# Hybrid decoder block on 8 cores: casts of the expert table at an even pace, none beside the first gates, two decodings one round earlier, x narrowed into two tiles

**Trace summary.** How to read it: one execution, slowest core, us unless ns; L and a number is a source line. 1 busy time by engine, 2 the same in 40 slices (tenths; PEclk the granted TensorE clock), 3 DMA queues, 4 the chain that set the end, 5 groups by cost and what they waited for, 6 DMA issues and landing times.

```text
span 2925.2 us, 46345 instructions; the slowest of 8 cores (2894.1 to 2925.2 us)
## 1 busy us (share of the span) xinstructions
PE 2454.2 (84%) x13476; PEld 1207.5 (41%) x13701; DVE 1651.4 (56%) x4789; ACT 899.4 (31%) x1696; POOL 1240.7 (42%) x1137
## 2 busy tenths in 40 slices
PE   3578876775537897789989998998999899999998
PEld 2344433332324343345444444444444444444444
DVE  2348886886637487878477775547777321101011
ACT  2333333332336132333233333323333331211111
POOL 3453545534400054663545545354564433333332
PEclk9888988888769999889999999999999999999999
DMA  9899999985398899987787676767766676766662
GB/s 217 212 135 151 151 140 151 127 136 97 98 198 256 246 215 212 216 237 232 214 252 224 211 221 193 231 191 249 245 207 202 197 223 190 240 202 188 179 208 87
DMA packets 411315, 569.24 MB, mean 195 GB/s; under 512 B 13888, under 2 KB 281920, under 8 KB 399936
## 3 DMA queue, kind: packets, MB, share of 16 engines
q1 hardware_dynamic: 372816, 494.36, 56.1%
q0 software_dynamic: 38256, 71.91, 20.7%
HBM read 538.50 MB, written 166.72 MB: 241 GB/s over the span
## 4 chain that ended last, share of the span: by engine, by line
PE 58%; POOL 11%; DMA 9%; DVE 8%; issue 8%; SPq 4%; ACT 1%; DVEq 0%; POOLq 0%; ACTq 0%
PE pb L550 25%; PE pb L583 24%; DMA gates<-GST 5%; POOL DW L785 4%; PE pb L535 3%; POOL DW L768 2%; PE pr L1275 2%; SPq L372 2%; PE pr L1152 2%; SPq L381 2%; PE pr L1344 2%; POOL DW L775 1%; DMA GT<-gates 1%; DMA STAGE<-w_in 1%; POOL AT L508 1%
## 5 line engine op out<-in xcount | busy, mean ns | idle before, releaser
L508 POOL TENSOR_TENSOR AT<-AT,GT 128x512 bf16<-128x512 bf16 x480 | 613.0, 1280 | 1193.5 <-ACT AT L616 1191.7
L550 PE MATMUL pb<-XNP,UT 128*128 128x512 bf16 x4096 | 992.7, 386 | 0.0
L583 PE MATMUL pb<-VT,AT 128*128 128x512 bf16 x3927 | 943.8, 381 | 52.9 <-DMA VT<-uvb 15.4
L583 PEld LDWEIGHTS pb<-VT,AT 128*128 128x128 bf16 x4096 | 402.6, 98 | 536.6 <-issue 61.0
L694 DVE TENSOR_TENSOR ACC<-pb,ACC 128x512 f32<-128x512 f32 x256 | 175.9, 688 | 761.3 <-PE pb L583 722.0
L616 ACT ACTIVATE AT<-pb 128x512 bf16<-128x512 f32 x512 | 305.7, 597 | 891.1 <-PE pb L550 890.6
L550 PEld LDWEIGHTS pb<-XNP,UT 128*128 128x128 bf16 x4096 | 392.2, 99 | 423.3 <-issue 27.8
L607 ACT ACTIVATE GST<-pb 128x512 bf16<-128x512 f32 x512 | 289.6, 596 | 543.7 <-PE pb L535 454.2
L535 PE MATMUL pb<-OH 128*128 128x128 bf16 x2048 | 191.1, 227 | 130.7 <-ACT GST L607 97.8
L671 DVE TENSOR_TENSOR OH<-IOT,IDXT 128x2048 bf16<-128x2048 bf16 x128 | 181.7, 1419 | 186.3 <-PE pb L535 126.9
L535 PEld LDWEIGHTS pb<-OH 128*128 128x128 bf16 x2048 | 150.3, 100 | 219.4 <-issue 145.8
(11 more groups left out here) (174 smaller groups left out, 2114.4 us busy)
## 6 DMA issues: line engine op xcount, KB each, us to landing
UT<-uvb SPq DMA_DIRECT2D x256, 512.0 KB, 6.3
VT<-uvb SPq DMA_DIRECT2D x64, 2048.0 KB, 13.6
uvb<-uv POOLq DMA_DIRECT2D x64, 1024.0 KB, 34.6
gates<-GST SPq DMA_DIRECT2D x64, 1024.0 KB, 8.9
GT<-gates SPq DMA_DIRECT2D x64, 1024.0 KB, 7.7
XT<-xs SPq DMA_DIRECT2D x32, 512.0 KB, 9.3
scs<-SCS SPq DMA_DIRECT2D x11, 1024.0 KB, 15.1
SC<-scs SPq DMA_DIRECT2D x11, 1024.0 KB, 12.5
```

The costliest lines, as they stand in the source:

```text
L508: g.tensor_tensor(out=a_v, in0=a_v, in1=GT[gg % NG][:, 0:n // 32, (i % 8) * 32:(i % 8) * 32 + 32], op=ALU.mult).then_inc(a_ok, 1)
L550: mm = t.matmul(HB[i % 2][:, 0:n], lhsT=UT[k % NU][:, i % 2, kc * 128:(kc + 1) * 128], rhs=XNP[p % 2][:, 0:PASSES[p], kc * 128:(kc + 1) * ...
L583: mm = t.matmul(VB[out_n % 3][:], lhsT=AT[sv % 2][:, x, blk * 128:(blk + 1) * 128], rhs=VT[w % NV][:, x, :], start=(x == 0), stop=(x == 15))
```

**Starting point.**

- median of 3 runs: 2926.34 us (2924.34 to 3186.12)
- profiled execution, its own time: 2926.78 us
- its span (slowest core): 2925.2 us; cores 2894.1 to 2925.2 us
- TensorE busy: 2454.2 us (84%)
- VectorE busy: 1651.4 us (56%)
- GpSimd busy: 1240.7 us (42%)
- ScalarE busy: 899.4 us (31%)
- chain that ended last: PE 58%, POOL 11%, DMA 9%, DVE 8%, issue 8%

**Reference program.**

```python
def peer(x, wq, subkeys, u_tab, v_tab):            # 8 heads, 128 keys a side, top 16, 16384 experts
    q = jnp.matmul(xt, wq).reshape(T, H, 2, PEER_DQ // 2)
    scores = jnp.einsum('thpc,hpkc->thpk', q, subkeys)
    half_s, half_i = lax.top_k(scores, K)
    cand_s = (half_s[:, :, 0, :, None] + half_s[:, :, 1, None, :]).reshape(T, H, K * K)
    cand_i = (half_i[:, :, 0, :, None] * PEER_NKEYS + half_i[:, :, 1, None, :]).reshape(T, H, K * K)
    top_s, pos = lax.top_k(cand_s, K)
    eidx = jnp.take_along_axis(cand_i, pos, axis=-1)
    gates = jax.nn.softmax(top_s, axis=-1)
    # per token: sum over its experts of gate * gelu(u_e . x) * v_e

def reference(x, ...):
    y = rms_norm(h, norm1_g)
    # r_q, r_k, r_v, r_g, s_q, s_k, s_v = split(y @ w_in); retention -> ret_out; window attention -> swa_out
    h = h + jnp.matmul(concat([ret_out, swa_out]), w_out)
    h = h + peer(rms_norm(h, norm2_g), peer_wq, peer_subkeys, peer_u, peer_v)
    return rms_norm(h, final_g)
```

**Patch.** The casts' pace in the rounds is spread over 16 rounds up to 52, where it was spread over 14 up to 48. GpSimd issues no cast between the rounds and the end of the first pass's gates (it waits for all 128 quads); the rest follow at every seventh slot of pass 0, where it was every fifth. Two decodings (of the blocks b = 1 and b = 3) go from rounds 8 and 13 to rounds 7 and 12. In the prefix, GpSimd narrows x to bf16 into two tiles in turn (XB, and DW1, which is otherwise free there), two chunks ahead of its use. The stores of the first two chunks of gates are issued at the end of the attention's program on SyncE, before it waits for the attention's last stores; the first loads of the experts follow behind both. Helpers that always took the same branch (`by_pool`, `units_of`, `units_ready`) are gone, with no instruction changed by that.

```diff
--- before.py
+++ after.py
@@ -24,9 +24,7 @@
 LOGG = [math.log(1.0 - 2.0 ** (-5.0 - h)) for h in range(4)]
 NP0 = 64
 CAST_PRE = 7
-CAST_OWN = 48
-CAST_GATES = 50
-CAST_ROUNDS = 14
+CAST_OWN = 52
 NBLK = 16
 PASSES = [4, 4, 4, 4]
 P = len(PASSES)
@@ -41,7 +39,7 @@
 U_FROM = 8
 TAKE_AT = [1, 4, 6, 9, 11]
 EXP_AT = [5, 8, 10, 13, 15]
-DECODE_AT = [5, 8, 10, 13, 15]
+DECODE_AT = [5, 7, 10, 12, 15]
 BLOCK = [o - 1 for o in TAKE_AT] + [b for b in range(16) if b + 1 not in TAKE_AT]
 PLACE = [BLOCK.index(b) for b in range(16)]
 RECT = [(0, 1, 16, 0), (1, 1, 8, 16), (2, 2, 8, 24), (4, 4, 4, 40), (8, 8, 1, 56)]
...
@@ -360,6 +347,10 @@
                 e.wait_ge(af_ok, n)
             else:
                 e.wait_ge(a_ok, n - AHEAD)
+
+        def store_gates(e, c):
+            e.wait_ge(g_ev, 8 * (c + 1))
+            e.dma_start(out=g_d[c], in_=GST[c % 2][:].rearrange("p i t -> p (i t)")).then_inc(st_g[c % 2], 16)
 
         def expert_sync(e):
             def load_u(k):
@@ -412,15 +403,12 @@
                 e.wait_ge(t_out, b + 1)
                 e.dma_start(out=out_d[BLOCK[b] * 128:(BLOCK[b] + 1) * 128, :], in_=ACC[:, k, :]).then_inc(st_out[k], 16)
 
-            def store_gates(c):
-                e.wait_ge(g_ev, 8 * (c + 1))
-                e.dma_start(out=g_d[c], in_=GST[c % 2][:].rearrange("p i t -> p (i t)")).then_inc(st_g[c % 2], 16)
-
             un = 0
             for c in range(4 * PASSES[0]):
-                store_gates(c)
                 if c == 0:
                     load_xnt(0)
+                if c >= EARLY // 2:
+                    store_gates(e, c)
                 while un <= c + 1:
                     load_u(un)
                     un += 1
...
@@ -476,12 +464,7 @@
 
         def expert_pool(g, pcnt, casts):
 
-            for u in range(EARLY, 8 * PASSES[0]):
-                if by_pool(u):
-                    g.wait_ge(oh_raw, units_of(True, u) + 1)
-                    g.tensor_tensor(out=OH2[u % 2][:], in0=OH2[u % 2][:], in1=tok(u, 2), op=ALU.mult).then_inc(ohp_ok, 1)
-                if u == 16:
-                    casts_to(g, casts, CAST_GATES)
+            g.wait_ge(g_ev, 32 * PASSES[0])
             dec = iter(())
             for i in range(AHEAD // 2, NSL + 18):
                 for (pp, ss, o) in outs_finished(i - 2):
@@ -495,8 +478,10 @@
                         g.tensor_tensor(out=rstd3[:], in0=rstd3[:], in1=NHALF[:], op=ALU.pow).then_inc(t_rs, 1)
                 if i >= NSL:
                     continue
-                if 18 <= i < 128 and i % 5 == 3:
-                    casts_to(g, casts, min(NP0, CAST_GATES + (i - 18) // 5 + 1))
+                if i < 128 and i % 7 == 2:
+                    if 16 < i < AHEAD:
+                        g.wait_ge(v_mm, (i - 16) // 2)
+                    casts_to(g, casts, min(NP0, CAST_OWN + i // 7 - 1))
                 p, s, j = i // 128, (i // 16) % 8, i % 16
                 n = PASSES[p] * 128
                 gg = i // 8
...
@@ -927,6 +901,10 @@
                 e.wait_ge(st_sc, 16 * stored_scores(o))
             return SCS
 
+        def narrowed(c):
+
+            return DW[1][:, 0:D] if c < NCH and c % 2 == 1 else XB[:]
+
         def attention_sync(e):
             e.dma_start(out=g1t[:], in_=g1).then_inc(ld_g1, 16)
 
@@ -995,6 +973,9 @@
                     e.wait_ge(s_eva, 2 * o)
                     e.wait_ge(s_evd, 2 * o)
                     e.dma_start(out=sc_d[PLACE[b]], in_=SCS[:]).then_inc(st_sc, 16)
+                if o == NBLK:
+                    for x in range(EARLY // 2):
+                        store_gates(e, x)
 
         def attention_pool(g, pcnt, casts):
             g.memset(NHALF[:], -0.5).then_inc(pool_s, 1)
@@ -1003,9 +984,11 @@
             def narrow(c):
 
                 g.wait_ge(ld_x[c % 4], 16 * (c // 4 + 1))
-                if c > 0:
+                if c > NCH:
                     g.wait_ge(xtr_mm, c)
-                g.tensor_copy(out=XB[:], in_=XT[c % 4][:]).then_inc(xb_ok, 1)
+                elif c > 1:
+                    g.wait_ge(xtr_mm, c - 1)
+                g.tensor_copy(out=narrowed(c), in_=XT[c % 4][:]).then_inc(xb_ok, 1)
 
             def load_wq(gr):
                 if gr >= 2:
@@ -1040,12 +1023,14 @@
             g.dma_start(out=DECC[:], in_=decc).then_inc(ld_c2[1], 16)
             g.dma_start(out=IOT2[:], in_=iot2).then_inc(ld_c2[2], 16)
             narrow(0)
+            narrow(1)
             stat(0)
             g.wait_ge(ld_const[4], 16)
             for c in range(NCH):
                 if c in (0, 4, 8):
                     load_wq(c // 4 + 1)
-                narrow(c + 1)
+                if c + 2 <= NCH:
+                    narrow(c + 2)
                 stat(c + 1)
                 g.wait_ge(rope_ok, c + 1)
                 g.tensor_tensor(out=FD[:, 0:256], in0=FD[:, 0:256], in1=FD[:, 256:512], op=ALU.add).then_inc(pool2_s, pcnt.one())
@@ -1116,7 +1101,7 @@
                     g.wait_ge(pool2_s, pcnt.n)
                     g.tensor_tensor(out=rden[:], in0=rden[:], in1=NONE[:].to_broadcast([128, 8]), op=ALU.pow).then_inc(rden_ok, 1)
                     g.wait_ge(rden_ok, o + 1)
-                    casts_to(g, casts, CAST_PRE + (CAST_OWN - CAST_PRE) * min(o + 1, CAST_ROUNDS) // CAST_ROUNDS)
+                    casts_to(g, casts, CAST_PRE + (CAST_OWN - CAST_PRE) * (o + 1) // NBLK)
                 for b in range(PASSES[0] + 1):
                     if o == DECODE_AT[b]:
                         dec = decode(g, pcnt, b)
@@ -1173,7 +1158,7 @@
                 else:
                     t.wait_ge(ptt_d, c - NCH - 1)
                 for kc in range(8):
-                    tr = t.transpose(out=bank[:, kc * 128:(kc + 1) * 128], in_=XB[:, kc * 128:(kc + 1) * 128], identity=identb[:])
+                    tr = t.transpose(out=bank[:, kc * 128:(kc + 1) * 128], in_=narrowed(c)[:, kc * 128:(kc + 1) * 128], identity=identb[:])
                 tr.then_inc(xtr_mm, 1)
 
             def key_transpose(c):
```

More of the change, by code:

```diff
@@ L124, in stored_scores @@
     return sum(1 for x in range(1, o) if x not in TAKE_AT)
[L127 to L134, removed]
 def keys_in(o):
@@ L351, in build @@
         tr_mm, idxt_ok, oh_ok, gm, g_ev = sem("tr_mm"), sem("idxt_ok"), sem("oh_ok"), sem("gm"), sem("g_ev")
-        oh_raw, ohp_ok = sem("oh_raw"), sem("ohp_ok")
         t_ss, t_rs, t_out = sem("t_ss"), sem("t_rs"), sem("t_out")
@@ L459, in expert_sync @@
                 if chunk < 64 and i - 2 >= quad_slot(8 * chunk + 7):
-                    store_gates(chunk)
+                    store_gates(e, chunk)
                     chunk += 1
@@ L528, in quad @@
             u = g // 4
-            if g % 4 == 0:
-                units_ready(t, u + 1)
+            t.wait_ge(oh_ok, u + 1)
             if g >= 2:
@@ L598, in idx_evict @@
             if b >= 2:
-                units_ready(a, 8 * (b - 1))
+                a.wait_ge(oh_ok, 8 * (b - 1))
             a.activation(out=IDXT[b % 2][:], in_=PT[:, 0:384], func=AF.Copy).then_inc(idxt_ok, 1)
@@ L655, in tok @@
             return IDXT[(u // 8) % 2][:, c:c + 16].rearrange("p (a w) -> p a w", w=2).unsqueeze(2).to_broadcast([128, 8, 128, 2])
[L657 to L661, removed]
         def unit(v, stp, u):
@@ L673, in unit @@
             yield
[L674 to L677, removed]
+            v.tensor_tensor(out=OH1[u % 2][:], in0=io, in1=tok(u, 0), op=ALU.is_equal).then_inc(dve_s, stp.one())
             yield
-            if not by_pool(u):
-                v.wait_ge(dve_s, made)
-                v.tensor_tensor(out=OH2[u % 2][:], in0=OH2[u % 2][:], in1=tok(u, 2), op=ALU.mult).then_inc(oh_ok, 1)
+            v.wait_ge(dve_s, made)
+            v.tensor_tensor(out=OH2[u % 2][:], in0=OH2[u % 2][:], in1=tok(u, 2), op=ALU.mult).then_inc(oh_ok, 1)
             yield
```

**Estimate beforehand.** The prediction took the bound to differ by stage: store waits beside casts in the gates, decoding stops in the rounds. Terms 39 - 8 + 24 + 7 + 7 = 69 us saved, 2926 - 69 = 2857 us, range 2820 to 2893 us.

**After the run.** New time over old: 0.9779, so faster.

| | before | after |
|---|---|---|
| median | 2926.08 us (10 runs) | 2871.51 us (10 runs) |
| ratio, 95% interval | | 0.9779 (0.9734 to 0.9823) |
| profiled execution | 2926.78 us | 2840.68 us |
| spans of the 8 cores | 2894.1 to 2925.2 us | 2809.1 to 2839.1 us |

In 2 of the 10 executions of either kernel the cores of one die or both ran at a lower clock: the medians count these, while the ratios and the scatter given here leave them out and compare the others. By the ratio the kernel is 2.2% faster, about 65 us, and its interval, worth 52 to 78 us, does not settle whether it is more than 2%; the medians are 54.6 us apart.

A forecast was written before the change was run, and what follows sets the result against it.

The forecast's parts named there:

- The gates' stage: Gates of the first pass: without casts, two store waits shrink to about 15 and 12 us, 39 us saved.
- The GT loads: GT loads on the chain: the next cast now falls beside them, 8 us lost.
- The rounds: Rounds with a decoding: moved one round earlier, it is over before HIF is reached; 12 us each, two rounds, 24 us.
- The prefix: Prefix: narrowing x stands between VectorE's and TensorE's work in each chunk; an estimated 7 us saved.
- Pass 0: Pass 0: casts at every seventh slot instead of every fifth ease TensorE's and DMA's load, 7 us saved.
- that same rival: Casts run into rounds 14 and 15, backlog fills the gates' start, late casts delay pass 0 loads; 2930 us, no separate chance.

**Why the prediction was right, and where its terms were off.**

The kernel's median was 2871.5 us instead of 2926.1 us, and the ratio of the comparable executions 0.9779 (0.9734 to 0.9823), worth 65 us; 2857 us had been forecast, with 2820 to 2893 us as the range. Whether it is faster by over 2%, to which the forecast gave 0.62, the interval leaves open. Stages below are means of the 8 cores of one profiled execution.

**Main cause.** Two of the four parts carry the gain. With the decodings alone moved, the kernel had a ratio of 0.9929; with the casts alone changed, 0.9878; with both, 0.9768, which is that of the whole change within the intervals. The casts' part comes from the gates of the first pass: with no cast issued beside it, that stage fell from 171 to 127 us, and with four casts of the changed kernel put back beside it, it was 164 us. The decodings' part is a wait: VectorE, which may overwrite HIF only when GpSimd's decoding has read it, stood 17.1 us in front of it in round 8 and 16.4 us in round 13 until the decoding of that round was over, and 0.2 us after the move.

**The gates' stage**, from the last eviction of scores to the last quad (forecast: 39 us saved, as casts slow the stores of GST). Measured 43.5 us, by the mechanism forecast. Two waits for such stores, of 15 and 12 us, were forecast to remain; on the slowest core's chain there is one, of 6.85 us. So the 66 us of the two long stores (39.62 and 26.77 us) were not all to be had, though the stores are fast now; what else holds the stage at 127 us is not shown. Over 56 cores of seven kernels the stage took 128 us plus, us for us, the time that casts took on the 16 DMA engines, within 12 us but for one core, which took 24 us more. After the change the stage's own loads and stores took the engines 103 of 126 us. The Trainium skill, DMA: Bandwidth & Descriptors, section on queues, rings and completion order, says that each DMA engine takes turns between the queues that have work, a packet at a time; by that rule a cast beside the stores takes its time from them. The trace agrees in the shares (64.5% for SyncE's queue beside 25.6% for the casts before, 81.8% beside 0.7% after); the turns themselves are in no number here.

**The GT loads** that bring the gates back in behind the last quad (forecast: 8 us lost to the cast that now falls beside them). The mechanism was right, the term too small. From the last quad to the first V matmul it was 23.5 instead of 15.5 us, 8.0 us more. Four kernels with a cast behind the last quad had 23.5 to 24.2 us, four without one 15.5 to 15.8. But the chain runs through a second GT load, on the slowest core 24.22 us instead of 15.57 us, with further casts beside it: the way from the first V matmul to slot 32 grew from 46.0 to 52.2 us. Without the two casts issued there it was 47.4 us. Together 14 us were lost, where 8 had been forecast.

**The rounds** (forecast: 12 us each in rounds 8 and 13, as HIF then waits for nothing). The two rounds gave 15.1 and 14.2 us, so of the allowance of nearly 4 us a round for work left to GpSimd (a stop had cost 15.7 us, 12 were taken) little was needed. The other rounds, for which nothing was forecast, gave 8.7 us more. With decodings and casts changed together they gave 7.2 us; with the casts alone 2.3 us, and with the decodings alone they lost 4.5. Why the two do more together is not shown.

**The prefix** (forecast: 7 us). The first STB, VectorE's write that marks the first own round, came 13.2 us earlier, nearly twice the forecast. It is the narrowing into two tiles that does it: with that and the early stores of gates taken out, it came 13.3 us later again, and the early stores are issued only behind the rounds. Whether it reaches the end is not shown: that kernel had a ratio of 0.9768 (0.9723 to 0.9813), beside 0.9779 with them.

**Pass 0** (forecast: 7 us from the wider spacing). Measured 6.5 us from the first V matmul to slot 128, which is near the forecast in part by luck: it is 6.2 us lost up to slot 32, as above, and 12.7 us gained behind it, where 7 had been forecast. How much of the gain is the spacing is not shown, as the casts left behind slot 32 are also fewer, 9 instead of 11. With 11 left at every fifth slot that stretch took 414.5 and 423.5 us in two kernels and with 13 421.9; with 9 and 8 at every seventh 401.8 and 399.3.

**What the sum left out.** The tail of the rounds, from the last STB to the last scores, grew by 5.8 us; with the casts alone changed it grew by 3.1, and with them held back but not moved into rounds 14 and 15, by nothing. This stood in the forecast as part of the way in which the gain would be lost, and not as a term.

**The size of the total.** The terms made 69 us; the profiled execution gained 86 and the timed ratio is worth 65. That the sum lies so near the timed gain is in part luck, since prefix, rounds and gates each gave more than their terms, and the GT loads and the tail took more. The likely reason for the difference between 86 and 65 is the other half of that same rival: casts of the last rounds that are not done when the gates begin. In the profiled execution they took at most 7 us of a core's gates' stage. In a kernel whose program is the same up to the last quad they took up to 27 us, and that stage up to 164 us. That the slower executions of the changed kernel are slow for this reason is argued from that and not shown, since they have no trace.

**What to carry to other kernels.**

Where a stage keeps the DMA engines busy (82% here without the casts), a background transfer beside it can cost its full engine time; move it to a stage that is bound by something else, and count what it costs there: with the casts only held back behind the gates and none of them moved forward, 27 of the 43 us were lost again in pass 0. Before moving work of a helper engine, look for the instruction on another engine that may not overwrite its input: the wait in front of it, in the waits by engine, gives the price of the round, and one round earlier can make it vanish. Leave the last transfers of a backlog time to finish before the stage that they would disturb, or the gain may vary from run to run.

**What the runs showed of the hardware.**

A listed MB of the casts is dearer than one of SyncE's loads and stores: before, in the gates' stage, 5.24 MB in the casts' queue (five casts, each writing 1 MB of bf16 from 2 MB of float32) took 44 us of the 16 engines (8.5 us a MB), and 33.20 MB in SyncE's queue took 112 us (3.4 us a MB). I had not expected the stage to follow the casts' engine time one to one (slope 1.00, correlation 0.96, over 56 cores), the less so as SyncE's queue took only 103 of the 126 us without them. The line rests on cores with nearly none of that time and cores with 32 to 48 us; the eight between, with 11 to 27 us, lie 3 to 24 us above it.

The clock was lower in the stage with the stalls: the granted clock was 0.78 over the gates' stage before (785 to 958 us) and 0.89 after (752 to 878 us), each a mean of stretches at 2.4 and at 1.2 GHz, with 94.2 and 91.3 us of matmuls in it. The windows of core 2, before and after (length, busy us of PE, PEld, DVE, ACT and POOL, then clock, DMA share, GB/s):

```profile
785.00:958.00 173.00, 94.22 (x682) 53.95 (x680) 97.61 (x84) 78.47 (x146) 4.49 (x5) 0.78 0.90 223
```

```profile
752.00:878.00 126.00, 91.31 (x681) 52.58 (x682) 97.34 (x84) 77.03 (x143) 1.01 (x1) 0.89 0.83 256
```
